# VectorE's key decays, decay sums and middle weights at other steps of a DeltaNet layer's scan

## The chip, the cores and the metric

The kernel runs on one core of one Trainium2 chip. The metric is the device time of one execution in microseconds (us). Before the change the median of three runs is 2041.45 us (2038.69 to 2042.62).

## What is computed

One layer of a hybrid diffusion backbone over 512 latent tokens of width 1024 and 256 context tokens: adaptive layer norm, a token mixer, and PEER (retrieval of single-neuron experts). The part that matters here is the mixer's branch B, a bidirectional gated DeltaNet with 8 heads of 128 channels. Cut to its core:

```python
k = l2norm(silu(short_conv(h @ w_k)));  v, q alike (v not normed)   # conv over 5 tokens
gc = cumsum(g)                                       # per chunk and direction
decay = exp(where(i >= j, gc[i] - gc[j], -inf))
lmat = strict_lower(beta * (k @ k.T) * decay)        # unit lower triangular system
u, w = solve(I + lmat, [v * beta, k * beta * exp(gc)])
for chunk in chunks:                                 # the scan, six chunks of 128 here
    v_new = u - w @ S;  S = S * exp(g_last) + k_dec.T @ v_new
    o = q_dec @ S_old + attn @ v_new
```

## The kernel before, in words

Each engine has a program written out by hand, and semaphores tie them together. The 8 heads come one after the other. A head h has two phases. In `inverse(h)` the triangular systems are inverted by doubling, levels 3 to 6: TensorE multiplies, VectorE masks (T, line 1789) and adds (Xh, XTh, lines 1802 and 1807). In `scan(h)` both directions walk over six chunks, s = 0 to 5: TensorE forms key times state (`ks`, line 2614), VectorE the residual Rd (line 1823), TensorE solves (line 2629), VectorE copies Vn (line 1829), TensorE forms the update (line 2635), VectorE the new state St (line 1838), which the next step's line 2614 waits for.

The gaps of this chain on TensorE are filled with the projections of the next head n = h + 1, in blocks of three matmuls (lines 607 to 609): `fill(s, slot)`, with slot 0 after the `ks` products, slot 1 after the solve and slot 2 after the update. The order is K of the latents, K of the context, V of the latents, V of the context, Z, Q. Z's first block is in slot (4, 0). It writes the PSUM bank that held V of the latents, so it waits until VectorE has finished the four taps of that convolution (`conv`, `P_FREED`, line 2489).

VectorE does, between the chain's steps, the rest of head n: the taps of the short convolutions (`tap(0..3)`, line 1617), after ScalarE's middle tap, which needs the copy `cwm` made by `middle_weights` (line 1627); the decay differences dY (`decay`, line 1634), which ScalarE exponentiates; `decay_sums` (line 1641), which adds the two directions of dY into Lt, three instructions, both inputs in SBUF; `key_norms` (lines 1652 to 1661), which takes the diagonal of the key products in PSUM, adds epsilon to rk, inverts it, and at its end multiplies kds by it into kdr; and `couple` (line 1670), six products into Lt.

GpSimd (POOL) works for the same head: the low halves of the weights (w_lo, line 1288), four additions to `row` for the modulation (line 1381), `lengths` (line 1306), `block_entries` (T, line 1315), the scaled keys kS and Kd, the spread norms rst (line 1335).

In `inverse(h)` at level 6 TensorE waits for all four attention products (`att_done`), spreads the norms of head h - 1 (line 2593), and then projects block 5 of K of head n.

Head 0 has an opening of its own, in VectorE's main program: convolutions, `key_norms(0)`, `decay(0)`, the convolution of V of the context, `decay_sums(0)`, six couples, `pack_blocks(0)`. TensorE waits in it for the couples and for XTh.

Of the kernel before, what the change touches and what calls it, by code (L numbers as in the profile page):

```python
# [22 lines left out]
H = 8  # L23
NDIR = 2
NU = NCH * NDIR
# [4 lines left out]
FIRST = 3  # L30
# [157 lines left out]
def layer_kernel(nc, A):  # L188

    stack = ExitStack()  # L190
    with stack:
# [248 lines left out]
        key_norm = sem("key_norm")  # L440
# [1055 lines left out]
        def _(dve):  # L1496
# [150 lines left out]
            def key_norms(n):  # L1647

                dve.wait_ge(invr_done, n)
                for c in (2, 3, 4, 5, 0, 1):  # L1650
                    dve.wait_ge(kk, n * 3 + (1 if c >= CT else 2))
                    nc.vector.scalar_tensor_tensor(kk_diag[:, c, :], key_product(c), 1.0, ident, ALU.mult, ALU.mult,
                                                   accum_out=rk[:, c:c + 1]).then_inc(diag_sum, 1)
                dve.wait_ge(diag_sum, (n + 1) * NCH)
                nc.vector.tensor_scalar(rk[:, :], rk[:, :], L2_EPS, None, ALU.add).then_inc(key_norm, 1)
                dve.wait_ge(key_norm, n * 3 + 1)
                nc.vector.reciprocal(r2[:, :], rk[:, :]).then_inc(key_norm, 1)
                dve.wait_ge(key_norm, n * 3 + 2)
                dve.wait_ge(kd_done, n * 3)
                shape = "p (g d c) -> p g d c"  # L1660
                nc.vector.tensor_tensor(kdr[:, :].rearrange(shape, g=NG, d=NDIR),
                                        per_head(kds, n).rearrange(shape, g=NG, d=NDIR),
                                        r2[:, :].rearrange("p (g c) -> p g c", g=NG).unsqueeze(2).to_broadcast([P, NG, NDIR, 2]),
                                        ALU.mult).then_inc(key_norm, 1)

            def couple(n, c):

                dve.wait_ge(kk, n * 3 + (1 if c >= CT else 2))
                dve.wait_ge(lt, n * (NG + NCH) + (c // 2 + 1))
                nc.vector.scalar_tensor_tensor(Lt[:, c, :], key_product(c), r2[:, c:c + 1], Lt[:, c, :], ALU.mult,  # L1670
                                               ALU.mult).then_inc(lt, 1)
# [81 lines left out]
            def output_norms(f, src):  # L1753

                dve.wait_ge(ssqo, f + 1)
                nc.vector.tensor_scalar(ro[:, :], src, L2_EPS * RMS_EPS * P, None, ALU.add).then_inc(ro_done, 1)
# [19 lines left out]
                                        src[:, 0:8].rearrange("p (a b) -> p a b", b=2),  # L1776
                                        bc(b_ada[:, bass.ds(h * 4 + ADA_FIRST, 4)], 2), ALU.add).then_inc(mods_done, 1)

            def inverse(h, fin):

                tap = conv_of(h, Q_LAT)
                tap(0)
                tap(1)
                for lv in range(FIRST, LEVELS):
                    i = lv - FIRST
                    level_mask = rep(cst[:, C_LVL + lv * HB:C_LVL + (lv + 1) * HB], 3)
                    for g in range(2):
                        dve.wait_ge(mx_mm, h * 8 + (2 * i + g + 1))
                        nc.vector.tensor_tensor(T[:, 3 * g:3 * g + 3, :], bank[3 + g][:, 0:3 * HB].rearrange(b4, b=HB),
                                                level_mask, ALU.mult).then_inc(t_done, 1)  # L1790
                    if lv == FIRST:
                        tap(2)
                        tap(3)
                        if fin:
                            output_norms(h - 1, bank[4][:, 3 * P:3 * P + LAT])
                    if lv == FIRST + 2:
                        attention(h, 2)
                    for g in range(2):
                        if lv < LEVELS - 1:
                            x_v = pairs(Xh, lv, 3 * g, 3)  # L1800
                            dve.wait_ge(xt_mm, h * 6 + (2 * i + g + 1))
                            nc.vector.tensor_tensor(x_v, x_v, as_pairs(bank[5 + g][:, 0:3 * HB], lv), ALU.add).then_inc(x_done, 1)
                        dve.wait_ge(xtt_mm, h * 8 + (2 * i + g + 1))
                        new = bank[XTT_BANK[g]][:, 0:3 * HB]
                        if lv < LEVELS - 1:
                            xt_v = pairs(XTh, lv, 3 * g, 3)
                            nc.vector.tensor_tensor(xt_v, xt_v, as_pairs(new, lv), ALU.add).then_inc(xt_done, 1)
                            continue
                        nc.vector.tensor_copy(XT[half(0), 1, 3 * g:3 * g + 3, half(1)],
                                              new[half(0), :].rearrange(b4, b=HB)).then_inc(xt_done, 1)  # L1810
                        nc.vector.tensor_copy(XT[half(1), 0, 3 * g:3 * g + 3, half(0)],
                                              new[half(1), :].rearrange(b4, b=HB)).then_inc(xt_done, 1)
                    if lv == FIRST + 1:
                        attention(h, 0)
                        attention(h, 1)
                    if lv == FIRST + 2:
                        attention(h, 3)
# [34 lines left out]
            def scan(h, fin, more):  # L1852
# [3 lines left out]
                for s in range(NCH):  # L1856
# [3 lines left out]
                        for d in range(NDIR):  # L1860
                            residual(h, s, d)
                    if more:
                        if s == 0:
                            middle_weights(n)
                        if s == 1:
                            decay(n, range(0, 6))
                        if s in (2, 3):
                            tap(0)
                        if s == 4:
                            for c in (2, 3, 4, 5, 0, 1):  # L1870
                                couple(n, c)
                        if s == 5:
                            substitute(n, range(1, 3))
                    for d in range(NDIR):
                        new_values(h, s, d)
                    if more:
                        if s == 0:
                            tap(0)
                        if s == 1:
                            tap(2)  # L1880
                        if s in (2, 3):
                            tap(1)
                        if s == 2 and fin:
                            scale_output(h - 1)
                        if s == 5:
                            substitute(n, range(3, BLK - 1))
                            gate_output(h)
                            unpack_blocks(n)
# [12 lines left out]
                    if more:  # L1901
                        if s == 1:
                            tap(3)
                            decay(n, range(6, NU))
                        if s in (2, 3):
                            tap(2)
                            tap(3)
                        if s == 2:
                            decay_sums(n)
                        if s == 3:  # L1910
                            key_norms(n)
                        if s == 4:
                            modulation(h, bank[1])
                            tap(0)
                            tap(1)
                            pack_blocks(n)
                            tap(2)
                            tap(3)

            def whole_conv(o):  # L1920

                tap = conv_of(0, o)
                for i in range(4):
                    tap(i)
# [9 lines left out]
            dve.wait_ge(gate_act, 6)  # L1934
            nc.vector.tensor_scalar(nexp[:, :], nexp[:, :], -1.0, None, ALU.mult).then_inc(gate_done, 1)
            whole_conv(V_LAT)
            key_norms(0)
            decay(0, range(NU))
            whole_conv(V_CTX)
            decay_sums(0)  # L1940
            for c in (2, 3, 4, 5, 0, 1):
                couple(0, c)
            pack_blocks(0)
            substitute(0, range(1, BLK - 1))
            unpack_blocks(0)
# [2 lines left out]
            for h in range(1, H - 1):  # L1948
                inverse(h, True)
                scan(h, True, True)  # L1950
            inverse(H - 1, True)
            scan(H - 1, True, False)
            nc.vector.tensor_scalar(mods[:, 4 * KB:5 * KB, :], mods[:, 4 * KB:5 * KB, :], 1.0, None,
                                    ALU.add).then_inc(mods_done, 1)
# [450 lines left out]
        def _(pe):  # L2405
# [121 lines left out]
            def inverse(h, fin):  # L2527
# [7 lines left out]
                for lv in range(FIRST, LEVELS):  # L2535
# [10 lines left out]
                    if lv == FIRST + 1:  # L2546
                        pe.wait_ge(silu, h * 5 + 5)
                        for c in range(LAT):
                            last = mm(bank[1][:, c * P:(c + 1) * P], kT[:, (c + CT) * P:(c + CT + 1) * P],
                                      qT[:, c * P:(c + 1) * P], start=True, stop=True)  # L2550
                        last.then_inc(kk, 1)
                    if lv == 6 and fin:
                        pe.wait_ge(att_done, h * 4 + 4)
                        spread_norms(h - 1)
                    if h < H - 1:
                        project(h + 1, K_LAT, K_EARLY[lv])
                    if lv == FIRST:
                        pe.wait_ge(z_done, h + 1)
                        pe.wait_ge(kev, h * 2 + 2)
# [514 lines left out]
```

## Time and profile before

| what | value |
|---|---|
| median of three runs | 2041.45 us |
| the profiled execution's own time | 2037.75 us |
| its span, first to last instruction | 2035.9 us |
| TensorE busy (matmul) | 1968.3 us, 97% |
| VectorE busy | 1493.3 us, 73% |
| ScalarE busy | 948.6 us, 47% |
| GpSimd busy | 1043.5 us, 51% |
| mean granted TensorE clock | 0.993 |
| share of TensorE in the chain that ended last | 87% |

All start times in rows are us from the span's start. A timeline row has the start, the time from the first start to the last end, the engine, the line, the operation, its output and inputs and shapes, and in brackets the idle time of the engine ahead of it and what ended it. The scan that the rows show is that of head 3 (272 to 328 us with its inverse); heads 1 to 6 repeat it every 56 us.

### The profile page before, as it was taken

How to read it: one execution, taken by the hardware profiler on the slowest of the kernel's cores; microseconds unless marked ns; L12 is line 12 of the kernel's file. 1: busy time of each engine (PE TensorE's matmuls, PEld its weight loads, DVE VectorE, ACT ScalarE, POOL GpSimd, SP SyncE). 2: the span in 40 equal slices, each digit the busy share in tenths (PEclk: the TensorE clock that was granted, in tenths of full speed). 3: DMA queues.
4: the chain of work that ended last, by engine and by line, in shares of the span. 5: the costliest groups of instructions: out<-in, count | busy, mean ns of one | idle time of the engine just before them, and what ended most of it. 6: DMA issues, size and time to landing. Idle time of an engine off the chain costs nothing.

```text
span 2035.9 us, 36049 instructions
## 1 busy us (share of the span) xinstructions
PE 1968.3 (97%) x12502; PEld 1753.5 (86%) x12502; DVE 1493.3 (73%) x3430; ACT 948.6 (47%) x1695; POOL 1043.5 (51%) x657
## 2 busy tenths in 40 slices
PE   5799999999999998999999999999999999999997
PEld 2688888888878878889999999999998888888886
DVE  4788888888421146779889677777468888888888
ACT  3555555445342235334334578888533333333332
POOL 0346555665334475447899776666763222222222
PEclk9899999999999999999999999999999999999999
DMA  7323223332222363335888799999999999999993
GB/s 275 116 79 110 89 100 110 110 105 83 68 93 94 124 207 130 106 106 168 274 284 270 251 314 360 361 366 367 395 359 373 361 379 353 360 348 352 365 346 120
DMA packets 151777, 469.93 MB, mean 231 GB/s; under 512 B 15632, under 2 KB 46576, under 8 KB 148464
## 3 DMA queue, kind: packets, MB, share of 16 engines
q1 hardware_dynamic: 108064, 300.13, 42.1%
q0 software_dynamic: 36864, 134.23, 18.1%
q10 hardware_dynamic: 6736, 34.08, 4.2%
q8 instruction: 69, 1.13, 0.2%
q14 instruction: 44, 0.36, 0.1%
HBM read 415.38 MB, written 53.00 MB: 230 GB/s over the span
## 4 chain that ended last, share of the span: by engine, by line
PE 87%; DVE 6%; POOL 2%; issue 1%; ACT 1%; DMA 1%; SPq 1%; POOLq 0%; ACTq 0%; DVEq 0%
PE bank L2978 25%; PE bank L607 14%; PE bank L609 14%; PE bank L608 14%; PE bank L2965 4%; POOL w_lo L1288 2%; PE pair L607 2%; PE pair L609 1%; PE pair L608 1%; DVE cv L1617 1%; PE bank L2577 1%; PE bank L2567 1%; PE pair L2629 1%; PE bank L2910 1%; DMA ada_c<-w_ada 1%
## 5 line engine op out<-in xcount | busy, mean ns | idle before, releaser
L1288 POOL TENSOR_TENSOR w_lo<-raw,w_hi 128x1024 fp32r<-128x1024 f32 x148 | 362.2, 2451 | 391.8 <-ACT w_hi L808 171.8
L607 PE MATMUL bank<-lat_hi,w_hi 128*128 128x384 f32 (+2 forms) x1488 | 535.8, 360 | 4.2 <-DVE lat_lo L2080 2.6
L609 PE MATMUL bank<-lat_hi,w_lo 128*128 128x384 f32 (+2 forms) x1488 | 521.5, 350 | 0.0
L608 PE MATMUL bank<-lat_lo,w_hi 128*128 128x384 f32 (+2 forms) x1488 | 521.0, 350 | 0.0
L1441 POOL DMA_INDIRECT rows<-peer_v,e_row x128 | 136.7, 1068 | 337.3 <-DVE pair L2298 317.3
L607 PEld LDWEIGHTS bank<-lat_hi,w_hi 128*128 128x128 f32 x1488 | 281.3, 189 | 18.2 <-issue 4.5
L609 PEld LDWEIGHTS bank<-lat_hi,w_lo 128*128 128x128 f32 x1488 | 280.5, 189 | 17.9
L608 PEld LDWEIGHTS bank<-lat_lo,w_hi 128*128 128x128 f32 x1488 | 281.2, 189 | 13.4 <-issue 0.2
L1288 POOL TENSOR_TENSOR w_lo<-raw_more,w_hi 128x1024 fp32r<-128x1024 f32 x80 | 199.8, 2500 | 92.7 <-ACT w_hi L1025 64.2
L2978 PE MATMUL bank<-w_lo,c_hi 128*128 128x512 f32 x768 | 237.1, 389 | 0.0
L2978 PE MATMUL bank<-w_hi,c_lo 128*128 128x512 f32 x768 | 237.1, 389 | 0.0
L2978 PE MATMUL bank<-w_hi,c_hi 128*128 128x512 f32 x768 | 237.1, 389 | 0.0
L1219 ACT CAST c_hi<-cf 128x384 fp32r<-128x384 f32 x128 | 65.6, 513 | 314.7 <-PE bank L2978 310.3
L2159 DVE SCALAR_TENSOR_TENSOR rows<-rows,pair 128x1024 f32<-128x1024 f32 x128 | 153.7, 1214 | 52.0 <-DMA rows<-peer_u,e_row 51.8
L2978 PEld LDWEIGHTS bank<-w_hi,c_lo 128*128 128x128 f32 x768 | 144.1, 188 | 30.0
L2978 PEld LDWEIGHTS bank<-w_lo,c_hi 128*128 128x128 f32 x768 | 144.1, 188 | 30.0
L2978 PEld LDWEIGHTS bank<-w_hi,c_hi 128*128 128x128 f32 x768 | 144.1, 188 | 29.8
L1025 ACT CAST w_hi<-raw 128x1024 fp32r<-128x1024 f32 x150 | 157.0, 1047 | 26.5 <-DMA raw<-w 11.6
L2298 DVE SCALAR_TENSOR_TENSOR pair<-rows,e_coef,pair 128x1024 f32<-128x1024 f32 x127 | 163.0, 1283 | 0.3
L1441 POOL DMA_INDIRECT rows<-peer_u,e_row x128 | 139.5, 1090 | 26.0 <-issue 19.8
L1025 ACT CAST w_hi<-raw_more 128x1024 fp32r<-128x1024 f32 x118 | 123.2, 1045 | 15.0 <-DMA raw_more<-w 6.9
L1185 ACT ACTIVATE hole_j<-hole_j,eidT 128x128 f32<-128x128 f32 x384 | 121.8, 393 | 14.8 <-DVE hole_j L2242 11.1
(403 smaller groups left out, 3581.2 us busy)
## 6 DMA issues: line engine op xcount, KB each, us to landing
raw<-w SPq DMA_DIRECT2D x210, 512.0 KB
raw_more<-w SPq DMA_DIRECT2D x142, 512.0 KB
g_dram<-gs ACTq DMA_DIRECT2D x24, 1024.0 KB
gu_dram<-gu SPq DMA_DIRECT2D x120, 192.0 KB
gq<-g_dram SPq DMA_DIRECT2D x45, 512.0 KB
gl<-gu_dram SPq DMA_DIRECT2D x28, 768.0 KB
ada<-w_ada SPq DMA_DIRECT2D x32, 512.0 KB, 3.4
dY<-gc_dram SPq DMA_DIRECT2D x8, 768.0 KB, 4.2
```

The source lines that it names most:

```text
L607: nc.tensor.matmul(out, hi, rh, start=start, stop=False)
L608: nc.tensor.matmul(out, hi, rl, start=False, stop=False)
L609: return nc.tensor.matmul(out, lo, rh, start=False, stop=stop)
L1025: nc.scalar.copy(w_hi[:, q % RING, :], raw_at(raw_slot(q))).then_inc(hi_done, 1)
L1185: last = nc.scalar.activation(mark_, mark_, ACT.Copy, scale=eidT[:, 2, 4 * g + v:4 * g + v + 1])
L1219: nc.scalar.copy(c_hi[:, y % 4, :], cf[:, y % 2, :]).then_inc(ch, 1)
L1288: nc.gpsimd.tensor_sub(w_lo[:, slot, :], raw_at(slot % 2 if src is None else src), w_hi[:, slot, :].bitcast(F32)).then_inc(split_done, 1)
L1441: nc.gpsimd.indirect_dma_start(rows[:, q % ROWS, :], None, table, bass.IndirectOffsetOnAxis(ap=e_row[:, q % P:q % P + 1], axis=0)).then_in ...
L2159: nc.vector.scalar_tensor_tensor(row, row, 1.0, pair[:, :], ALU.mult, ALU.mult, accum_out=e_dot[:, q:q + 1]).then_inc(row_used, 1)
L2298: nc.vector.scalar_tensor_tensor(pair[:, :], rows[:, x % ROWS, :], weight, pair[:, :], ALU.mult, ALU.add).then_inc(row_used, 1)
L2965: last = mm(bank[z][:, v * P:(v + 1) * P], hole_j[:, 4 * z + v, 0:P], hole_i[:, 4 * z + v, 0:P], start=True, stop=True)
L2978: last = mm(bank[V_BANK[t][e]][:, :], c_[:, y % 4, own], w_[:, y % RING, e * 512:(e + 1) * 512], start=start and n == 0, stop=stop and n == 2)
```

## The change

- `key_norms` loses its last instruction (kdr), which becomes `key_decays(n)`, run in scan step 4 after the Vn copies.
- `couple` gets a wait for the reciprocal r2.
- `middle_weights(n)` goes from scan step 0, ahead of the Vn copies, to `inverse(h)`, level 4, after the two T masks.
- `decay_sums(n)` goes from the end of scan step 2 to scan step 3, after Vn and tap 1 and ahead of the new states.
- In head 0's opening `decay(0)` goes ahead of `key_norms(0)`, and the convolution of V of the context goes behind the couples and the key decays.
- On TensorE, at level 6, block 5 of K goes ahead of the wait and the spread norms.

```diff
                 nc.vector.reciprocal(r2[:, :], rk[:, :]).then_inc(key_norm, 1)
+
+            def key_decays(n):
+
                 dve.wait_ge(key_norm, n * 3 + 2)
                 dve.wait_ge(kd_done, n * 3)
@@ def couple(n, c)
                 dve.wait_ge(kk, n * 3 + (1 if c >= CT else 2))
+                dve.wait_ge(key_norm, n * 3 + 2)
@@ VectorE: def inverse(h, fin, more=True)
+                    if lv == FIRST + 1 and more:
+                        middle_weights(h + 1)
                     if lv == FIRST + 2:
                         attention(h, 2)
@@ VectorE: def scan(h, fin, more)
-                        if s == 0:
-                            middle_weights(n)
@@ after the Vn copies
                         if s == 0:
                             tap(0)
+                        if s == 4:
+                            key_decays(n)
                         if s == 1:
                             tap(2)
                         if s in (2, 3):
                             tap(1)
+                        if s == 3:
+                            decay_sums(n)
@@ at the end of a step
-                        if s == 2:
-                            decay_sums(n)
                         if s == 3:
                             key_norms(n)
@@ head 0
             whole_conv(V_LAT)
+            decay(0, range(NU))
             key_norms(0)
-            decay(0, range(NU))
-            whole_conv(V_CTX)
             decay_sums(0)
             for c in (2, 3, 4, 5, 0, 1):
                 couple(0, c)
+            key_decays(0)
+            whole_conv(V_CTX)
             pack_blocks(0)
...
-            inverse(H - 1, True)
+            inverse(H - 1, True, False)
@@ TensorE: def inverse(h, fin)
+                    if h < H - 1:
+                        project(h + 1, K_LAT, K_EARLY[lv])
                     if lv == 6 and fin:
                         pe.wait_ge(att_done, h * 4 + 4)
                         spread_norms(h - 1)
-                    if h < H - 1:
-                        project(h + 1, K_LAT, K_EARLY[lv])
```

## Rows read from the trace of the kernel before

**Rows 1.** Waits of all engines, 110 to 560 us: total us, times, longest.

```profile
PE pair L2629 <- DVE Rd L1823: 5.5, 13, 0.7
PE bank L2593 <- DVE att L1749: 1.3, 7, 0.2
```

**Rows 2.** Timeline of TensorE, head 3, scan step 4.

```profile
306.78 0.39 PE L2614 MATMUL pair<-St,kS 128*128 128x128 f32 x2
...
307.60 0.47 PE L607 MATMUL bank<-lat_hi,w_hi 128*128 128x512 f32 x1
...
310.57 0.49 PE L2629 MATMUL pair<-Rd,XT 128*128 128x128 f32 x2 [0.66 <-DVE Rd L1823]
```

**Rows 3.** Timeline of VectorE, head 3, scan steps 3 and 4.

```profile
300.41 1.09 DVE L1641 TENSOR_TENSOR Lt<-dY 128x256 f32<-128x256 f32 x3
...
302.97 0.74 DVE L1617 SCALAR_TENSOR_TENSOR cv<-bank,cw,cv 128x504 f32<-128x504 f32 x1
305.24 0.35 DVE L1838 SCALAR_TENSOR_TENSOR St<-St,egl,pair 128x128 f32<-128x128 f32 x1 [1.53 <-PE pair L2635]
...
305.95 1.51 DVE L1617 SCALAR_TENSOR_TENSOR cv<-bank,cw,cv 128x504 f32<-128x504 f32 x2
...
308.75 1.07 DVE L1655 TENSOR_SCALAR rk<-rk 128x6 f32<-128x6 f32 x1
```

**Rows 4.** Timeline of GpSimd, head 3, scan steps 3 and 4.

```profile
302.08 2.38 POOL L1288 TENSOR_TENSOR w_lo<-raw,w_hi 128x1024 fp32r<-128x1024 f32 x1 [14.43 <-ACT w_hi L808]
304.42 5.37 POOL L1381 TENSOR_TENSOR row<-row,ada 128x512 f32<-128x512 f32 x4
```

**Rows 5.** Timeline at 141 us; the third row is line 1661's: min/median/max ns.

```profile
140.91 1.30 POOL L1381 TENSOR_TENSOR row<-row,ada 128x512 f32<-128x512 f32 x1
141.33 0.91 DVE L1661 TENSOR_TENSOR kdr<-kds,r 128x12 f32<-128x12 f32 x1
...
L1661 DVE TENSOR_TENSOR kdr<-kds,r x8: 170/170/914, 84.3 to 478.4; 128x12 f32<-128x12 f32 x8
```

**Rows 6.** Timeline of VectorE and GpSimd at 945 to 952 us.

```profile
944.96 2.29 DVE L2207 TENSOR_TENSOR hot<-bf,cst 128x2048 f32<-128x2048 f32 x1
...
945.87 3.64 POOL L1288 TENSOR_TENSOR w_lo<-raw_more,w_hi 128x1024 fp32r<-128x1024 f32 x1 [1.76 <-ACT w_hi L1025]
947.17 4.50 DVE L2207 TENSOR_TENSOR hot<-bf,cst 128x2048 f32<-128x2048 f32 x1
```

**Rows 7.** Timeline of VectorE and GpSimd, head 3, inverse and scan step 0.

```profile
277.85 0.35 DVE L1802 TENSOR_TENSOR Xh<-Xh,bank 128x192 f32<-128x192 f32 x1 [1.23 <-PE bank L2567]
...
286.78 0.90 DVE L1627 COPY cwm<-cw 128x3 f32<-128x3 f32 x1
...
275.99 1.04 POOL L1335 TENSOR_TENSOR rst<-rno,cst 128x512 f32<-128x512 f32 x1
276.98 2.37 POOL L1288 TENSOR_TENSOR w_lo<-raw,w_hi 128x1024 fp32r<-128x1024 f32 x1
```

**Rows 8.** Timeline of head 0's opening, all engines.

```profile
102.18 0.66 PE L2506 MATMUL bank<-cst,kT 128*128 128x128 f32 x2 [5.81 <-DVE XTh L1737]
...
87.52 2.04 DVE L1617 SCALAR_TENSOR_TENSOR cv<-bank,cw,cv 128x254 f32<-128x254 f32 x4
...
90.48 1.64 DVE L1670 SCALAR_TENSOR_TENSOR Lt<-bank,r,Lt 128x128 f32<-128x128 f32 x6
...
84.75 3.63 ACT L880 ACTIVATE dY<-dY,lnb 128x128 f32<-128x128 f32 x12
...
92.19 2.07 POOL L1315 TENSOR_TENSOR T<-Lt,cst 64x384 f32<-64x384 f32 x2 [6.76 <-DVE Lt L1670]
```

**Rows 9.** TensorE after idle stretches: two timeline rows, and a windows row (clock third from last).

```profile
76.86 0.35 PE L607 MATMUL bank<-ctx_hi,w_hi 128*128 128x256 f32 x1 [2.00 <-DVE cv L1617]
...
494.38 0.41 PE L2506 MATMUL bank<-cst,kT 128*128 128x128 f32 x2 [1.37 <-DVE XTh L1737]
...
78.00:81.00 3.00, 3.00 (x16) 3.00 (x15) 2.63 (x4) 2.29 (x3) 0.62 (x1) 0.50 0.95 354
```

More of the change, by code:

```diff
@@ L1777, in modulation, with inverse @@
                                         bc(b_ada[:, bass.ds(h * 4 + ADA_FIRST, 4)], 2), ALU.add).then_inc(mods_done, 1)
-            def inverse(h, fin):
+            def inverse(h, fin, more=True):
                 tap = conv_of(h, Q_LAT)
```

## The prediction

> **What bounds the kernel now.** The table of busy time comes first: TensorE is busy 97% of the span. So the waits are read next, of TensorE and for the heads only, and there is little to win: VectorE keeps it waiting 5.5 us for residuals (6 waits of 0.18 in scan step 3 of heads 1 to 6, 6 of 0.66 and one of 0.50 in step 4) and 1.3 us for attention products [rows 1]. The step 4 wait is in TensorE's timeline, 0.66 before 310.57 [rows 2]. Then the timelines of VectorE and GpSimd side by side. One thing in them decides this case. VectorE's rk instruction handles 6 elements and takes 1.07 us, until 309.82; the four additions of GpSimd end at 309.79 [rows 3, 4]. A copy of 3 columns takes 0.90 in step 0 [rows 7]. And kdr, a product of two SBUF tensors, takes 0.91 instead of 0.17 once, in head 0, where it ends at 142.24 and GpSimd's addition at 142.21 [rows 5]. So some VectorE instructions, those with two SBUF inputs among them, don't run while a GpSimd addition runs. They end 0.14 less than their own duration after it.
>
> Who comes next is seen at 945 us [rows 6]. VectorE's first product of two SBUF tensors ends at 947.25. GpSimd, issued at 945.87, has waited for it and ends at 949.51, 2.26 after it (alone it takes 2.38 [rows 4], so again some 0.14 less). VectorE's second was queued directly behind its first, yet it comes after GpSimd and ends at 951.67. The two engines take turns, one instruction each.
>
> **The parts.** *Decay sums, scan step 3.* Three additions, both inputs in SBUF, 1.09 us together in step 2 with GpSimd idle, 0.42 for one alone [rows 3]. They go between tap 1 and the new states, where VectorE idles 1.53 us (tap 1 from 302.97, St at 305.24) [rows 3]. That cover looks wide enough, but GpSimd isn't idle there: it works from 302.08 to 304.46 on w_lo and then on four additions back to back until 309.79 [rows 4]. Its start hangs on a ScalarE cast whose inputs the change leaves alone. Without the sums in step 2 VectorE comes to tap 1 some 0.65 earlier and to the first sum at about 303.0, in the middle of w_lo. By turns: sum 1 ends at 304.46 + 0.28 = 304.74, an addition at 304.74 + 1.15 = 305.89, sum 2 at 306.17, an addition at 307.32, sum 3 at 307.60. St then starts at 307.52 and not at 305.24. Its bounds: all three in one go behind w_lo, 305.4; all three behind the last addition, 310.7. I take turns, since that is what was seen [rows 6].
>
> What is late next, in order: TensorE's ks product in step 4 waits for St, until 307.92 instead of 306.78 [rows 2]. With it and its companions done (0.82 us) TensorE comes to Z's first block at 308.74; that block waits for the taps of V of the latents, which are queued behind the two St: 307.52 + 0.55 + 1.51 [rows 3] = 309.6, against 307.60 before [rows 2]. From Z's start to the step 4 solve are 2.31 us of matmuls (307.60 to 310.57 less the wait of 0.66) and some 0.1 for refilling, so the solve starts at 312.0 instead of 310.57: +1.43. In this the waits of 0.18 and 0.66 are already gone: Rd would be ready at about 311.7, because the additions, delayed to 310.1, are over when rk comes at 310.8 and rk takes 0.17. Six heads: +8.6. In head 0's scan, where the old wait is 0.50, the same sum gives +1.6.
>
> *Key decays.* kdr leaves the path to Rd: -0.1 at most, and Rd doesn't end the wait any more, so nothing. In step 4 it stands before St, ahead of which VectorE idles over 1 us; if block_entries holds it up it costs GpSimd 0.2. Zero; without that cover up to 1 us a head. The added wait of the couples is for a reciprocal that is ahead of them on the same queue: zero.
>
> *Middle weights.* At level 4 the copy is issued at 277.85 - 1.23 = 276.62, in an idle stretch of 1.23 us. GpSimd is in rst until 277.03, so the copy ends at about 277.06, and its cover suffices [rows 7]. The margin is 0.41 us: issued later than 277.03 it would wait for w_lo, until 279.35, 1.5 us past the stretch. In step 0 VectorE wins 0.9 us, ScalarE's tap some 0.8, but TensorE waits for nothing there [rows 1]. Zero.
>
> *Spread norms.* Three matmuls of 512 columns (0.7 us) now stand ahead of the wait of 0.18 [rows 1]: -0.18 in heads 1 to 6, -1.1. Head 7 has no such block and keeps its wait.
>
> *Head 0's opening.* TensorE idles until 102.18 for XTh, 5.81 us [rows 8]. The chain now: exponentials end at 88.38 on ScalarE, V_CTX convolution until 89.56, sums, couples from 90.48 to 92.12, block_entries [rows 8]. With the convolution out of the way the last sum follows the last exponential, until 88.75, and the couples end at about 90.35: -1.75. The decays moved ahead run against a w_lo of GpSimd until 82.7 and then last until 85.9; ScalarE starts its exponentials at the same time as before, so they end as before, and the norms fit beside them. The convolution (2.04) now lies beside block_entries (2.07) [rows 8]. I take -1.75; its bounds are 0 (the convolution or kdr gets in the way of block_entries) and -3.4 (TensorE, restarted earlier, also gets its full clock back earlier).
>
> **The clock.** After 2.00 us of idling at 76.86 the granted clock was 0.50 from 78 to 81, that is 1.2 and not 2.4 GHz; after 1.37 us at 494.38 nothing of the sort is there [rows 9]. The change makes two idle stretches per head, 1.42 (306.5 to 307.92, the ks product having moved up by 0.28) and 0.86 us, with 0.82 us of work between: 2.28 together, near those that cost the clock. A stretch like that one [rows 9], some 3.4 us at half the clock, costs 1.7 us. Bounds 0 and 7 x 1.7 = 12 us; I take two of seven, +3.4, since neither stretch alone reaches 2.00.
>
> **Sum.** 8.6 + 1.6 - 1.1 - 1.75 + 3.4 = +10.8 us. Against the profiled execution (2037.75 in all, span 2035.9) that is 2048.5. The median of the runs shown is 3.7 above that execution, and I forecast the median: 2041.45 + 10.8 = 2052. With 0 to 7 slow stretches and the opening's bounds this case runs from 2045 to 2062.
>
> **A rule weighed.** The Trainium skill, SBUF — State Buffer, section "Who interferes with whom", says that a VectorE instruction with two SBUF inputs contends with a GpSimd instruction that reads SBUF, and that the second to issue fully blocks until the first finishes. The trace agrees (0.91 instead of 0.17), and by that rule too the move speaks against the change. It doesn't say who comes next when both have more queued; read as first issued, first served, it would let three queued sums through only behind all the additions that were issued earlier, the upper bound above.
>
> **The rivals.** *The sums pass in one go* (faster). If they don't contend, or VectorE keeps the memory once it has it, St is late by at most 0.2 us and the waits of 0.18 go, the 0.66 shrinks by 0.1 to all of it: -0.4 to -1.1 per head over seven heads, with opening and norms -5.5 to -10: 2031 to 2036. For it: 128 x 256 elements are short, and the rows on turns are of long instructions. Against it: kdr is shorter still and was held up. It decides from the point that sum 3 ends before about 305.4. Chance 0.15. *The sums go behind all the additions* (slower): St at 310.6, 3.1 later than in my case: 7 x 3.1 more, 2074. The turns seen speak against it [rows 6]: 0.02. *The copy misses its gap* (slower): six heads by 1.5 us on top, 2061; margin 0.41 in every head: 0.03. *It evens out*: the stall comes to 0.6 us per head, because Z isn't late, and opening and norms pay for it: 2040 to 2044, for which GpSimd would have to be a whole addition ahead. 0.05.
>
> **How the numbers follow.** My case has 0.75. A measurement of this kernel can tell about 0.2%, 4 us, from no change. Faster is the first rival, 0.15; within 0.2% the last, 0.05; slower the rest, 0.80. The range is my case's own from 2045, drawn down to 2044 for a smaller stall, up to 2061.
>
> **What would show it.** Line 1641 in heads 1 to 7: three instructions of 1.4 to 1.5 us each in place of 0.42, ending 2.3 us later than the new state began before. Between them single additions of line 1381, the group of four lasting 6.5 instead of 5.37. TensorE's waits: a new one of 1.4 for St ahead of line 2614 and one of 0.9 for the taps ahead of Z, seven times each; those for Rd and (but for head 7) att gone. rk at 0.17. The copy of line 1627 at 0.4 to 0.5 in the inverse. The opening's wait for XTh ending near 100.4. The windows of the scans show whether the clock fell. I am wrong if line 1641 stays at 0.42 each or St starts by 305.5.

## The result, and the profile after

The changed kernel takes 2047.3 us (median of 6 runs, 2044.97 to 2049.41), the kernel before 2040.58 beside it (6 runs, 2038.69 to 2042.62): ratio 1.0033, 95% interval 1.002 to 1.0046, so slower by 6.7 us. The forecast for the median was 2052, within 2045 to 2062. The profiled execution took 2047.25 with a span of 2045.4, 9.5 more than the span before.

The waits come first (110 to 560 us; total us, times, longest us):

```profile
PE pair L2621 <- DVE St L1844: 9.9, 7, 1.4
PE bank L607 <- DVE cv L1617: 4.3, 7, 0.6
PE bank L2513 <- DVE XTh L1741: 1.4, 1, 1.4
PE bank L2600 <- DVE att L1753: 0.2, 1, 0.2
```

The 13 waits for residuals and six of the seven for attention products [rows 1] are gone. Two new ones stand in every head's scan: 1.4 for the new state ahead of line 2621 (2614 before) and 0.6 for the taps ahead of Z's block. Together they are 14.2 us of idling, where 6.6 went.

The same stretch as [rows 2 to 4] in the timeline after; single instructions of a group come from narrow windows of it:

```profile
303.56 2.37 POOL L1288 TENSOR_TENSOR w_lo<-raw,w_hi 128x1024 fp32r<-128x1024 f32 x1 [14.14 <-ACT w_hi L808]
304.46 1.75 DVE L1641 TENSOR_TENSOR Lt<-dY 128x256 f32<-128x256 f32 x1
305.88 1.46 POOL L1381 TENSOR_TENSOR row<-row,ada 128x512 f32<-128x512 f32 x1
306.13 1.50 DVE L1641 TENSOR_TENSOR Lt<-dY 128x256 f32<-128x256 f32 x1
307.42 1.33 POOL L1381 TENSOR_TENSOR row<-row,ada 128x512 f32<-128x512 f32 x1
307.55 1.49 DVE L1641 TENSOR_TENSOR Lt<-dY 128x256 f32<-128x256 f32 x1
308.83 1.33 POOL L1381 TENSOR_TENSOR row<-row,ada 128x512 f32<-128x512 f32 x1
308.96 0.33 DVE L1844 SCALAR_TENSOR_TENSOR St<-St,egl,pair 128x128 f32<-128x128 f32 x1
...
309.35 0.49 PE L2621 MATMUL pair<-St,kS 128*128 128x128 f32 x2 [1.41 <-DVE St L1844]
...
311.12 0.47 PE L607 MATMUL bank<-lat_hi,w_hi 128*128 128x512 f32 x1 [0.62 <-DVE cv L1617]
...
312.27 0.17 DVE L1655 TENSOR_SCALAR rk<-rk 128x6 f32<-128x6 f32 x1
...
313.27 0.38 PE L2636 MATMUL pair<-Rd,XT 128*128 128x128 f32 x2
```

Read the ends (start plus duration): w_lo 305.93, sum 306.21, addition 307.34, sum 307.63, addition 308.75, sum 309.04, addition 310.16. Each sum ends 0.28 or 0.29 after the GpSimd instruction ahead of it, and each addition 1.12 or 1.13 after a sum: strict turns, and each instruction costs its own duration less some 0.15 (0.42 for a sum and 1.28 for an addition, where nothing holds them). Counted from the start of w_lo (303.56 here, 302.08 before), St comes at +5.40 (forecast 307.52 - 302.08 = 5.44), ks at +5.79 (5.84), Z at +7.56 (7.52), the solve at +9.71 (9.9).

The rows of four lines (min/median/max ns, first and last start us):

```profile
L1641 DVE TENSOR_TENSOR Lt<-dY x24: 412/1495/1747, 87.4 to 479.8; 128x256 f32<-128x256 f32 x24
L1655 DVE TENSOR_SCALAR rk<-rk x8: 172/172/172, 87.0 to 484.5; 128x6 f32<-128x6 f32 x8
L1627 DVE COPY cwm<-cw x8: 159/512/519, 69.8 to 450.5; 128x3 f32<-128x3 f32 x8
L1664 DVE TENSOR_TENSOR kdr<-kds,r x8: 160/806/1000, 90.1 to 487.9; 128x12 f32<-128x12 f32 x8
```

The sums' median went from 0.418 to 1.495 (the three of head 0 still take 0.41 to 0.43; in each other head the first takes 1.75), rk from 1.07 to 0.172 in every head. The copy takes 0.51: it is held, and its gap in the inverse covers that. kdr is now held by block_entries in step 4, to 0.8 in four heads and 1.0 in one, in front of a new state that isn't due yet.

The clock, in windows (granted clock third from last; the third window lies in the second):

```profile
300.00:356.00 56.00, 53.97 (x558) 48.04 (x557) 49.18 (x156) 28.29 (x56) 32.45 (x22) 1.00 0.30 100
356.00:412.00 56.00, 53.85 (x545) 47.47 (x544) 47.27 (x151) 26.50 (x51) 32.42 (x22) 0.97 0.29 100
368.00:371.00 3.00, 3.00 (x7) 2.39 (x8) 2.93 (x20) 0.46 (x1) 1.67 (x2) 0.50 0.55 180
```

The first window ran through at 2.4 GHz; in the second the clock stood at 1.2 GHz in the 3 us from 368 on, behind the two idle stretches of head 4's scan. From one head to the next are 56.82 us where that doesn't happen and 58.3 to 58.6 where it does: 1.5 to 1.8 each. It came in three of the seven scans, and a fourth time in head 7's inverse. Before, a head had 56.0 us.

The opening, TensorE's timeline (only its waits):

```profile
90.26 0.63 PE L2513 MATMUL bank<-cst,vT 128*128 128x128 f32 x4 [2.09 <-DVE Lt L1674]
92.26 1.11 PE L2513 MATMUL bank<-cst,kT 128*128 128x128 f32 x4 [1.38 <-DVE cv L1617]
100.21 0.66 PE L2513 MATMUL bank<-cst,kT 128*128 128x128 f32 x2 [2.99 <-DVE XTh L1741]
```

The wait for XTh ends at 100.21, not 102.18 [rows 8] (1.86 earlier, counted from the first copy of middle weights). It is shorter than before (2.99 for 5.81) partly because TensorE has a new one of 1.38 for the convolution, now behind the couples.

**Where the 9.5 us are.** Both traces are read from the first copy of middle weights on (69.75 us after, 69.86 before), so that the loads ahead of it drop out. Head 0's first new state comes 2.65 us earlier, head 7's 8.84 later: 7 x 0.82 = 5.7 from head periods at full clock, 3 x 1.5 = 4.5 from clock stretches, some 1.2, what is left of the sum, for the one in head 7's inverse, and -2.65. The rest of the kernel took 0.8 longer, which is within what it varies by (below).

### The profile page after: what moved, and what is told of

It is laid out like the page before. It is cut to its first block, busy times and chain, and to the rows that moved or that the text cites. A ratio compares the mean times of both kernels' runs of the same rounds, so it can differ in the third digit from the quotient of the medians.

```text
span 2045.4 us, 36049 instructions
## 1 busy us (share of the span) xinstructions
PE 1972.1 (96%) x12502; PEld 1756.9 (86%) x12502; DVE 1516.3 (74%) x3430; ACT 948.4 (46%) x1695; POOL 1046.3 (51%) x657
## 3 DMA queue, kind: packets, MB, share of 16 engines
q8 instruction: 69, 1.13, 0.2%
## 4 chain that ended last, share of the span: by engine, by line
PE 83%; DVE 7%; POOL 3%; DMA 2%; issue 1%; ACT 1%; SPq 1%; ACTq 0%; POOLq 0%; DVEq 0%
PE bank L2985 23%; PE bank L607 14%; PE bank L609 13%; PE bank L608 13%; PE bank L2972 4%; POOL w_lo L1288 2%; PE pair L607 2%; PE pair L609 1%; PE pair L608 1%; DVE Lt L1641 1%; PE bank L2584 1%; PE bank L2574 1%; DVE cv L1617 1%; DMA gq<-g_dram 1%; PE bank L2917 1%
## 5 line engine op out<-in xcount | busy, mean ns | idle before, releaser
L1185 ACT ACTIVATE hole_j<-hole_j,eidT 128x128 f32<-128x128 f32 x384 | 121.8, 393 | 14.5 <-DVE hole_j L2249 10.8
```

The lines of the kernel that those rows point to most:

```text
L1185: last = nc.scalar.activation(mark_, mark_, ACT.Copy, scale=eidT[:, 2, 4 * g + v:4 * g + v + 1])
```

## The experiments

The ratios are to the kernel before on the same chip, with their 95% intervals. A head's period is the distance of equal instructions in two neighbouring heads at full clock. e1 to e4 ran on one chip, e5 to e8 on a second and e9 to e11 on a third: times compare within these groups, ratios across them.

**e1: the sums back to step 2, all else as in the changed kernel.**

```diff
@@ scan, in step 3 behind tap 1 @@
-                        if s == 3:
-                            decay_sums(n)
@@ scan, at the end of step 2 @@
+                        if s == 2:
+                            decay_sums(n)
```

> The changed kernel, with the decay sums alone put back at the end of scan step 2. Turn-taking (my theory: the loss is the three sums alternating with GpSimd's instructions in step 3): line 1641 back at 0.42 us each, no TensorE wait for St ahead of the step 4 ks product and none for the taps ahead of Z, no half-clock stretch in the scans; waits of 0.18 (step 3) and about 0.6 (step 4) for Rd as before. What is left of the change gains: opening 2.0 to 2.8, norms 0.24 x 6, kdr 0.1 x 7, so about 5 us below the kernel before, ratio 0.9976. Rival (another part costs time as well: the middle weights, or the key decays at step 4): at or above the kernel before.

Measured: 2034.21 us, ratio 0.9971 (0.9961 to 0.998). All of the loss is the sums: without their move the change is faster than before. Rows of lines 1641 and 1655:

```profile
L1641 DVE TENSOR_TENSOR Lt<-dY x24: 411/418/422, 89.4 to 465.2; 128x256 f32<-128x256 f32 x24
L1655 DVE TENSOR_SCALAR rk<-rk x8: 172/1068/1083, 89.0 to 472.9; 128x6 f32<-128x6 f32 x8
```

Both new waits are gone, and rk waits again for the last of the four additions. A head has 55.5 us: 1.32 less than the changed kernel (the price of the sums at full clock), 0.5 less than before (norms and key decays; more on them below).

**e2 and e3: which sums are held up.** e1, with three additions of the sums' size written into a tile that the key norms overwrite, in the place where the changed kernel has the sums. They are extra work and enter no result. In e2 one input is in PSUM, in e3 both are in SBUF.

```diff
+            def spare_sums(second):
+                for g in range(NG):
+                    nc.vector.tensor_tensor(kk_diag[:, 2 * g:2 * g + 2, :], units(dY)[:, g, 0], second(g), ALU.add)
@@ scan, in step 3 behind tap 1 @@
+                            spare_sums(...)
```

> As e1_sums_back, with three spare additions of the sums' size (128 x 256, into a scratch tile) put where the changed kernel has its sums in step 3; one input in SBUF, one in PSUM. The outputs are unchanged. Turn-taking: they take 0.42 us each beside GpSimd's work, fit in VectorE's idle 1.5 us, and the time is that of e1 within 1 us. Rival (1.1 us more of any work ahead of the new state is what stalls TensorE): waits for St and for the taps as in the changed kernel, 7 us or more above e1.

> As e2_spare_psum, but both inputs of the spare additions in SBUF. Turn-taking: 4.5 us from the first to the last addition instead of 1.1, St 2.3 us late, a wait of 1.4 for St and 0.6 for the taps in each of 7 scans, line 1381 stretched to 5.6; time 1.3 x 7 = 9 us above e2, and 1.5 more for each half-clock stretch (2 to 4 of them). Rival: same as e2.

Measured: e2 2034.93 us, ratio 0.9977 (0.9967 to 0.9986); e3 2043.84, ratio 1.0016 (1.0006 to 1.0026). The spare additions, e2's and then e3's:

```profile
L1647 DVE TENSOR_TENSOR kk_diag<-dY,bank x21: 408/412/416, 135.0 to 467.9; 128x256 f32<-128x256 f32 x21
```

```profile
L1647 DVE TENSOR_TENSOR kk_diag<-dY x21: 1119/1484/1501, 133.6 to 478.7; 128x256 f32<-128x256 f32 x21
```

The same elements, the same place, the same GpSimd work beside them: 0.41 and never held with one PSUM input, 1.48 with two SBUF inputs. So it is neither the length of the work on VectorE nor the place in the queue, but the pair of SBUF inputs. e3's waits (total us, times, longest us) show the rest of the chain:

```profile
PE pair L2628 <- DVE St L1849: 6.8, 7, 1.0
PE bank L607 <- DVE cv L1617: 4.3, 7, 0.6
PE pair L2643 <- DVE Rd L1834: 1.1, 6, 0.2
```

The wait for St is 1.0 and not the 1.4 expected: e3 keeps step 3's wait for Rd, which makes TensorE later by itself; what else is in the 0.4 wasn't separated. The time is 8.9 above e2, as expected from the stalls (9); of the 2 to 4 half-clock stretches that were expected in the scans, e3's trace has one.

e3's head has 56.85 us, 1.35 above e2's 55.5, the same price as the move. The Trainium skill, SBUF — State Buffer, section "Who interferes with whom", says that a VectorE instruction with at most one SBUF input, outside its two-port modes, doesn't contend with GpSimd. e2's additions agree (412 ns).

**e4: only the sums moved, all else as before.**

```diff
@@ scan, in step 3 behind tap 1 @@
+                        if s == 3:
+                            decay_sums(n)
@@ scan, at the end of step 2 @@
-                        if s == 2:
-                            decay_sums(n)
```

> The kernel before with nothing changed but the decay sums, moved to step 3 as in the change. Turn-taking: 1.2 x 7 = 8.4 us above the kernel before plus 1.5 for each half-clock stretch (2 to 4): +11 to +14, ratio 1.0055 to 1.007; worse than the whole change by the 4 to 5 us that its other parts gain. Rival (the other parts share the loss): at most +5.

Measured: 2053.8 us, ratio 1.0063 (1.0047 to 1.008), some 13 above before. Waits (as above):

```profile
PE pair L2614 <- DVE St L1838: 9.9, 7, 1.4
PE bank L607 <- DVE cv L1617: 4.3, 7, 0.6
PE bank L2593 <- DVE att L1749: 1.3, 7, 0.2
```

The two new waits are the changed kernel's to the tenth. Four scans had a stretch at half the clock, and so had head 7's inverse. The two head periods without one are 57.17 and 57.51, 1.17 and 1.18 above the same two before (56.00 and 56.33): that is the sums' price against the kernel before.

**e5: the changed kernel, with the sums ahead of tap 0 in step 3,** directly behind that step's residuals.

```diff
@@ scan, in step 3 behind the residuals @@
+                        if s == 3:
+                            decay_sums(n)
                         if s in (2, 3):
                             tap(0)
@@ scan, in step 3 behind tap 1 @@
-                        if s == 3:
-                            decay_sums(n)
```

> The changed kernel, with the decay sums in step 3 straight behind the residuals, ahead of tap 0. By the timeline they then run from about 301.0 to 302.0 (head 3's times of the kernel before), just ahead of GpSimd's w_lo at 302.08. Turn-taking: 0.42 each, no wait for Rd in step 3 (0.3 us a head better than e1), and rk comes some 0.3 to 0.5 earlier, about when the third of GpSimd's additions ends (308.45): if it gets that boundary it takes 0.2 instead of 1.07 and the step 4 wait goes too (0.8 a head). Time 2 to 8 us below e1. Rival (the third sum meets w_lo): it waits 2.4 us for it, Vn and TensorE late in every head, 7 us or more above e1.

Measured: 2027.68 us, ratio 0.9939 (0.9923 to 0.9956): faster than both kernels, by 11.5 us in the medians than before. TensorE waits for VectorE in no scan. The timelines of VectorE and GpSimd show how near it goes:

```profile
299.60 1.09 DVE L1641 TENSOR_TENSOR Lt<-dY 128x256 f32<-128x256 f32 x3
300.60 0.73 DVE L1617 SCALAR_TENSOR_TENSOR cv<-bank,cw,cv 128x496 f32<-128x496 f32 x1
...
306.87 0.17 DVE L1655 TENSOR_SCALAR rk<-rk 128x6 f32<-128x6 f32 x1
...
300.67 2.37 POOL L1288 TENSOR_TENSOR w_lo<-raw,w_hi 128x1024 fp32r<-128x1024 f32 x1 [14.14 <-ACT w_hi L808]
...
305.72 1.30 POOL L1381 TENSOR_TENSOR row<-row,ada 128x512 f32<-128x512 f32 x1
307.10 1.28 POOL L1381 TENSOR_TENSOR row<-row,ada 128x512 f32<-128x512 f32 x1
```

The sums end at 300.69 and w_lo starts at 300.67. rk comes at 306.87, in the last 0.15 of an addition (until 307.02), and takes 0.17; in e1 it came 0.23 behind the start of one (305.94 to 306.17) and took 1.08.

**e6: e5 with rk and its reciprocal behind step 4's residuals** (and behind the key norms of head 0), to see whether e5's gain hangs on rk finding that boundary.

```diff
@@ key_norms @@
+            def key_lengths(n):
+                (wait for diag_sum, rk, reciprocal: moved here unchanged)
@@ scan, in step 4 behind the residuals @@
+                            key_lengths(n)
```

> As e5_sums_early, with the rk and reciprocal instructions moved behind the residuals of step 4. Theory (what is left of the loss in the kernel before is rk held up by GpSimd's addition, in front of Rd): no wait for Rd in step 4, TensorE without any wait in the scans, 0.8 us a head below e1 for sure, so 6 us below e1; equal to e5 within 1 us if e5's rk got the boundary. Rival (Rd is late for another reason, or the couples then stall block_entries): no gain over e5, or a new wait at Vn of step 4.

Measured: 2027.17 us, ratio 0.994 (0.9923 to 0.9956). rk is held again (1.12), off the path now, and the time is e5's. e5 doesn't need its luck: what counts is that nothing held stands ahead of the residuals.

**e7 and e8: the opening.** e7 is the kernel before with the opening's order alone (the key decays stay in the norms); e8 is e1 with the opening of before.

```diff
-            key_norms(0)
             decay(0, range(NU))
-            whole_conv(V_CTX)
+            key_norms(0)
             decay_sums(0)
             for c in (2, 3, 4, 5, 0, 1):
                 couple(0, c)
+            whole_conv(V_CTX)
```

> The kernel before with head 0's opening reordered alone (decays ahead of the norms, the convolution of V of the context behind the couples; kdr stays in the norms). Theory: XTh 1.8 to 2.0 us earlier, and TensorE's clock back earlier after it, 0.8: 2.0 to 2.8 us below the kernel before. Rival (the decays against GpSimd's w_lo push the norms and couples back): nothing gained.

> e1_sums_back with the opening as before: only the key decays, the middle weights and the spread norms are changed. Theory: 0.24 x 6 + 0.1 x 7 = 2.1 us below the kernel before; the copy of the middle weights at 0.4 to 0.5 us with nobody waiting for it. Rival: the copy or kdr at step 4 delays the inverse or block_entries, and it is at or above the kernel before.

Measured: e7 2038.67 us, ratio 0.9995 (0.9985 to 1.0005); e8 2036.08, ratio 0.9988 (0.9978 to 0.9998). e8 is 2.4 below before by its ratio, near the 2.1 that were expected; e7 misses the 2 us and more. So these were run again, all on one chip:

> The same kernel as e1_sums_back, beside e10_no_opening_again on the same chip. If the reordered opening is worth in the whole time what it is worth up to head 0's first step (2.4 to 2.7 us in the traces so far), this one is 2 to 3 us (0.10 to 0.15%) below e10. If the gain is lost again by the end, the two are within 0.5 us of each other.

> The same kernel as e8_no_opening: 2 to 3 us above e9 if the opening's gain reaches the end, within 0.5 us of it if not.

> The same kernel as e7_opening_only: 2 to 3 us below the kernel before if the opening's gain reaches the end, within 0.5 us if not.

Measured: e9 (e1's kernel) 2035.15 us, ratio 0.9976 (0.9967 to 0.9984); e10 (e8's) 2034.56, 0.9977 (0.9968 to 0.9986); e11 (e7's) 2038.6, 0.9998 (0.9988 to 1.0007). e9 is 0.6 above e10, not 2 to 3 below it, so the opening's gain doesn't show in the whole time. The intervals of e7 and e11 reach down to 3.1 and 2.4 us below before, so a gain isn't excluded either. It does show in the traces. From head 0's copy of middle weights to head 7's, before and then e11 (first and last start in the rows):

```profile
L1627 DVE COPY cwm<-cw x8: 164/902/910, 69.9 to 455.1; 128x3 f32<-128x3 f32 x8
```

```profile
L1627 DVE COPY cwm<-cw x8: 160/903/912, 69.3 to 452.1; 128x3 f32<-128x3 f32 x8
```

That is 385.2 against 382.8 (e7 382.7), and between e8 or e10 and e1 or e9 371.7 against 369.3 or 369.1: 2.4 to 2.6 us, still whole at head 7. Some of it goes in head 7's inverse. Its waits in TensorE's timeline, in e8 and then in e11:

```profile
490.69 0.41 PE L2513 MATMUL bank<-cst,kT 128*128 128x128 f32 x2 [1.38 <-DVE XTh L1741]
493.58 0.56 PE L2574 MATMUL bank<-T,W 64*64 64x64 f32 x12 [0.64 <-ACT W L943]
500.44 0.56 PE L2574 MATMUL bank<-T,W 64*64 64x64 f32 x12 [0.81 <-DVE T L1793]
```

```profile
491.36 0.41 PE L2506 MATMUL bank<-cst,kT 128*128 128x128 f32 x2 [1.38 <-DVE XTh L1737]
494.25 0.90 PE L2567 MATMUL bank<-T,W 64*64 64x64 f32 x12 [0.63 <-ACT W L943]
502.03 0.56 PE L2567 MATMUL bank<-T,W 64*64 64x64 f32 x12 [0.81 <-DVE T L1789]
```

The waits are the same, but behind them e11's matmuls run at 1.2 GHz (0.90 for 0.56), and the next wait ends 7.78 us after the one before and not 6.86: 0.9 lost. The windows show this stretch in the changed kernel, e2, e3, e7, e9 and e11 and not in e1, e5 and e6, all of them with the new opening; of those with the old one e4 has it, and before, e8 and e10 don't. So the opening alone doesn't decide it: e1 and e9 are one kernel, and only e9 has it. What follows head 7 took 1521.3 to 1524.8 us in the traces, in no order of the opening. It was 1521.4 to 1521.8 in the four traces whose clock doesn't fall again between head 7 and the last 10 us (e4, e5, e6, e8), and 1522.3 to 1524.8 in the nine where it falls at 765 to 784 us, for 3.4 to 10 us. The first copy itself starts anywhere from 69.3 to 76.1 us, 69.3 and 72.2 for one kernel (e11 and e7). So part of the gain may be lost to the clock there; where the rest of it goes, some 1.5 us, isn't settled.

## Why the prediction was right, and where its sizes were off

- **Turns at the SBUF: right.** The chain of ends in step 3 came to 0.04 us (St at +5.40 for +5.44). e2 and e3 show that it hangs on two SBUF inputs. The rivals "in one go" and "behind all the additions" are both refuted by line 1641 at 1.5 to 1.75 in heads 1 to 7.
- **The stall at the step 4 solve: mechanism right, +1.43 per head for 1.17** (e4 against before; 1.32 against e1, whose own wait is shorter). ks and Z came where forecast, the wait for Z was 0.62 and not 0.86. The step that failed is "2.31 us of matmuls and some 0.1 for refilling": from Z to the solve it took 2.15. A matmul behind an idle stretch takes some 0.15 us more (0.49 for 0.39 is the part that its row shows), and the old 2.31 already held that of the wait of 0.66. I added a refill where one was to be taken off; 2.41 for 2.15 is all of the 0.26 between 1.43 and 1.17.
- **Key decays and norms: priced too low,** -0.18 per head together. They measured -0.35 beside the stall (57.17 in e4, 56.82 in the changed kernel) and -0.5 without it (e1 against before). The norms bring 0.24 by their place in the trace (2.29 us from the last products of line 2550 to those of line 2584, 2.53 before), idle plus refill. The key decays were put at "-0.1 at most" on the path to Rd, and then at zero, since "Rd doesn't end the wait any more". That holds only while the sums stall TensorE. Without them the step 4 wait is 0.42 and not 0.66. Rd's rows, from before and then from e1:

```profile
310.17 0.35 DVE L1823 SCALAR_TENSOR_TENSOR Rd<-pair,nexp,Vt 128x128 f32<-128x128 f32 x1
```

```profile
307.39 0.31 DVE L1829 SCALAR_TENSOR_TENSOR Rd<-pair,nexp,Vt 128x128 f32<-128x128 f32 x1
```

  rk ends at 309.82 [rows 3] and at 307.25 (306.17 and 1.08). So Rd ends 0.70 behind rk with kdr between them and 0.45 without: kdr cost the path 0.25, not 0.1. Of the 0.35 beside the stall, 0.11 on top of the norms' 0.24 wasn't separated. The two errors, 0.26 for the refill and 0.17 here, are the difference between +1.25 per head as forecast and +0.82 as measured.
- **Middle weights: right.** Copy 0.51, no wait; its rival has no row.
- **Clock: right in kind.** Three stretches in the scans of 1.5, forecast two of 1.7; the fourth, in head 7's inverse, I hadn't counted. Whether it also makes the runs spread isn't shown: e5, whose trace has no such stretch between the opening and the last 10 us, spreads as far (2024.97 to 2030.46).
- **Opening: right up to head 0, not shown for the whole.** XTh 1.97 earlier (1.86 from the first copy), forecast 1.75, and 2.65 to 2.75 at the first scan with the clock back earlier, inside the bounds; but in the whole time e9 and e10 differ by 0.6 the other way. I had taken a gain at the start for a gain at the end.
- **The announced group of four at 6.5 us** was 5.63. The turns forecast 5.7 from the end of w_lo; 6.5 was a slip against my own chain.
- **The sum:** +10.8 forecast, +9.5 in the profiled executions, +6.7 in the medians. The profiled execution of before was 2.8 under its median beside this run, that of after at its own; so against the executions the forecast is 1.3 too high, and against the median some 5. That it came so near is partly luck: the heads were priced at +9.1 and cost 5.7, the clock at +3.4 and cost some 5.7, the opening gave 0.9 more by head 0 than its -1.75, and the rest of the kernel took 0.8 longer, so errors of both signs cancel.

## What to carry to other kernels

An idle stretch of VectorE isn't a cover for instructions with two SBUF inputs (nor for the small copy and rk, which have one) if GpSimd works in it: put the two engines' timelines side by side before moving them, and count one GpSimd instruction for each that is moved. The same three sums cost 1.3 us a head in the idle gap and nothing 2 us earlier in the same step, in a busier stretch of VectorE (e5). Taking an instruction off the path to a wait, as kdr here, gains nothing while a longer stall on the same chain already hides that wait. A gain that a trace shows at the start needs a whole-time measurement of its own.

## What the runs showed that I hadn't expected

- A wait costs more than it idles. e5 has none of e1's residual waits, 0.2 and 0.4 us per head, and a head that is 0.91 shorter: 0.15 on top of each. A wait that only got shorter gained its idle time alone (0.66 to 0.42 for the key decays, of e1's 0.5 in all).
- A held instruction of 3 to 12 columns can cost as much as a large one: rk 1.07, kdr 0.81, the copy 0.51, at 0.16 or 0.17 when free. What decides is how much of the GpSimd instruction is left: rk at 306.87 in e5, 0.15 ahead of its end, wasn't lengthened at all.
- Whether the clock falls behind an idle stretch isn't told by the stretch. With the same wait of 1.38 in head 7's inverse it fell in seven of the thirteen traces and not in the six others, and e1 and e9, one kernel, stand on either side; with those of 1.41 and 0.62 in the changed kernel's scans, in three of seven.
